# Experts' output rows added to the residual in memory by indirect accumulating transfers, in a two-layer decoder trunk on one core

## The chip, the core and the metric

One core of a Trainium2 chip runs the whole program. Its engines work side by side and meet at semaphores: TensorE (PE in the rows) multiplies matrices, VectorE (DVE), ScalarE (ACT) and GpSimd (POOL) work on tiles, SyncE (SP) only issues transfers, and 16 DMA engines carry all transfers whichever engine issued them. The metric is the device time of one execution in microseconds.

## The reference

Two residual layers over 512 tokens of width 1024, all in float32. Each layer does `x += mixer(rmsnorm(x))` and then `x += moe(rmsnorm(x))`. The part that matters here is the second one:

```
grp_p = softmax(hf @ w_group + b_group);  g_sel = argmax(grp_p);  g_w = grp_p[g_sel]
top_p, top_i = top_k(softmax(logits of group g_sel), 2)
weights = g_w * top_p / sum(top_p)            # two experts of 16 for each token
y = 0
for e in range(16):
    act = silu(hf @ w_gate[e]) * (hf @ w_up[e])     # 1024 -> 512
    y = y + combine[:, e] * (act @ w_down[e])       # 512 -> 1024
x = x + y
```

## The kernel before

The residual `x_sb` stays on the chip as four tiles of 128 tokens (`NT = 4`). After the mixer, the normed rows `h` are stored to memory (`h_rows`), the router picks two experts for each token, and VectorE and TensorE build for each expert the list of its tokens, at most 96 (`CAP`), in `idx`. An expert with more tokens than that would get further blocks; those are behind an `If` that is not taken on these inputs.

The experts run in 16 blocks, one expert each. A block needs three weight matrices of 2 MB each (gate, up, down). They come in through SP's queue into six buffers used in turn; SP issues the load that refills a buffer as soon as TensorE has finished with the matrices in it (`taken`). Every weight matrix is split into a high part (ScalarE, `high`, L903) and a low part (VectorE and for one quarter of `up` GpSimd, `low`, L1861 and L826), and every product is made of three matmuls (`three`, L1141 to L1143). One block in the order in which TensorE does it: `gate` of the next block with the transposes of the current `act` in its middle, the transposes of the rows of the block after next (`rows_T`), `down` of this block, `up` of the next one.

The rows of an expert come by an indirect gather from `h_rows` that GpSimd issues (`next_rows`, L781, after a small copy of the expert's index column, L778). In the loop GpSimd does only that and its quarter of the low parts (`up_low`). When `down` of a block is done, ScalarE copies its 96 output rows out of PSUM into `yb` (L1092) and stores them itself to `y_rows` (L1094). It first waits that the store before has landed, since there is one `yb`.

After block 14, GpSimd waits for the last store and issues eight indirect gathers from `y_rows` (`gather_outputs`, L798), two for each tile of tokens: the row of the token's first expert and that of its second. VectorE adds each, scaled by the router's weight, to `x_sb` (`add_gathered`, L1582). Rows that belong to block 15 or to nobody come from a block of zeros. The rows of block 15 don't go through memory: ScalarE copies them to `y_last` (L1084), TensorE spreads them to token order by a one-hot matrix (`rows_of_last`, L1154, in float32), and VectorE adds them with their weight (`add_last`, L1591). In the first layer these additions lie between the norms, transposes and first projections of the second layer (`norm_steps`); in the second layer they are followed by the store of the result. The order of work on every engine is the order in which the code is written; nothing is scheduled automatically.

## Time and profile before

| what | us |
|---|---|
| median of 3 runs (lowest, highest) | 1260.58 (1257.16, 1261.32) |
| the profiled execution, its own time | 1261.39 |
| its span, from the first to the last instruction | 1259.4 |
| TensorE busy | 1172.0 (93%) |
| VectorE busy | 897.9 (71%) |
| ScalarE busy | 672.3 (53%) |
| GpSimd busy | 195.5 (16%) |
| share of the 16 DMA engines' span on SP's queue, GpSimd's, ScalarE's | 53.9%, 5.3%, 2.6% |

The experts' blocks of the first layer lie between about 357 and 648 us of the span, those of the second between about 951 and 1245 us. The granted TensorE clock is given as a share of full speed. The share of the DMA engines in a window is the time that packets were under way, summed over 16 engines; packets of different queues overlap in it, so it can pass 1.

### The profile page before, as it was taken

To read this page: it belongs to the slowest core of one execution; us is meant where nothing else is said; L and a number is where in the kernel's file an instruction comes from. 1 tells how busy PE (TensorE), PEld (TensorE's weight loads), DVE (VectorE), ACT (ScalarE), POOL (GpSimd) and SP (SyncE) were. 2 spreads that over 40 slices of the span, in tenths; PEclk is the share of its full clock that TensorE was granted. 3 is DMA by queue.
4 is the path that set the end of the run, shared out by engine and by line. 5 is a ranking of instruction groups with operands and counts; after the bars stand their busy time and mean duration, and the time that the engine had idled before them with its cause. 6 is when DMAs were issued, how large, how long until landed. Compare 5 with 4: busy or idle time off the path is not lost.

```text
span 1259.4 us, 16896 instructions
## 1 busy us (share of the span) xinstructions
PE 1172.0 (93%) x5788; PEld 896.8 (71%) x5788; DVE 897.9 (71%) x1221; ACT 672.3 (53%) x842; POOL 195.5 (16%) x158
## 2 busy tenths in 40 slices
PE   5999899999799999999969999999979999999996
PEld 4776578878676777777647688887877677777763
DVE  4646578665578888888876246646657988888886
ACT  4334751133348878878843241132335788788772
POOL 1121000000013222222040000001001222222213
PEclk9999999899889999999999999999979999999998
DMA  6231110113499999999960240113259999999976
GB/s 225 93 90 68 67 64 5 67 70 132 164 330 378 380 391 384 381 383 385 383 235 1 71 139 15 68 67 126 75 213 316 384 377 381 391 384 380 383 287 213
DMA packets 129422, 281.75 MB, mean 224 GB/s; under 512 B 18944, under 2 KB 19456, under 8 KB 129360
## 3 DMA queue, kind: packets, MB, share of 16 engines
q1 hardware_dynamic: 119680, 246.98, 53.9%
q0 software_dynamic: 5888, 20.97, 5.3%
q10 hardware_dynamic: 3792, 12.98, 2.6%
q8 instruction: 37, 0.61, 0.2%
q14 instruction: 25, 0.20, 0.1%
HBM read 262.05 MB, written 18.87 MB: 223 GB/s over the span
## 4 chain that ended last, share of the span: by engine, by line
PE 72%; DVE 17%; ACT 4%; issue 3%; DMA 2%; POOL 1%; DVEq 0%; ACTq 0%; SPq 0%
PE PS L1141 20%; PE PS L1143 20%; PE PS L1142 20%; DVE expert_w_low L1861 4%; PE PS L1245 3%; DVE group_low L1647 2%; PE PS L1375 2%; PE PS L1403 1%; PE PS L1180 1%; PE PS L1355 1%; DVE AT L1746 1%; ACT group_high L927 1%; ACT prob L1032 1%; DVE hT_low L1631 1%; DVE x_sb L1591 1%
## 5 line engine op out<-in xcount | busy, mean ns | idle before, releaser
L1861 DVE TENSOR_TENSOR expert_w_low<-expert_w,weight_high 128x1024 fp32r<-128x1024 f32 x338 | 407.6, 1258 | 71.5 <-ACT weight_high L903 60.5
L903 ACT ACTIVATE weight_high<-expert_w 128x1024 fp32r<-128x1024 f32 x384 | 375.1, 1048 | 56.0 <-PE PS L1143 48.4
L1141 PE MATMUL PS<-weight_high,xgT_high 128*96 128x512 f32 x512 | 204.4, 399 | 2.6 <-DVEq L1871 2.6
L1143 PE MATMUL PS<-weight_high,xgT_low 128*96 128x512 f32 x512 | 203.3, 397 | 0.0
L1142 PE MATMUL PS<-expert_w_low,xgT_high 128*96 128x512 f32 x512 | 202.1, 395 | 0.0
L1141 PE MATMUL PS<-group_high,hT_high 128*128 128x512 f32 x416 | 172.9, 416 | 13.3 <-DVEq L1634 9.0
L1143 PE MATMUL PS<-group_high,hT_low 128*128 128x512 f32 x416 | 165.8, 399 | 0.0
L1142 PE MATMUL PS<-group_low,hT_high 128*128 128x512 f32 x416 | 165.5, 398 | 0.0
L1647 DVE TENSOR_TENSOR group_low<-group_w,group_high 128x1024 fp32r<-128x1024 f32 x68 | 80.6, 1222 | 49.2 <-ACT group_high L927 46.2
L1141 PE MATMUL PS<-weight_high,actT_high 128*96 128x512 f32 x256 | 103.4, 404 | 8.5 <-DVEq L1919 8.5
L1141 PEld LDWEIGHTS PS<-weight_high,xgT_high 128*96 128x96 f32 x512 | 83.3, 163 | 35.9 <-DVEq L1871 2.7
L1143 PEld LDWEIGHTS PS<-weight_high,xgT_low 128*96 128x96 f32 x512 | 83.1, 162 | 36.0
L1142 PEld LDWEIGHTS PS<-expert_w_low,xgT_high 128*96 128x96 f32 x512 | 83.5, 163 | 34.5
L826 POOL TENSOR_TENSOR expert_w_low<-expert_w,weight_high 128x1024 fp32r<-128x1024 f32 x30 | 87.9, 2930 | 100.0 <-ACT weight_high L903 100.0
L1141 PEld LDWEIGHTS PS<-group_high,hT_high 128*128 128x128 f32 x416 | 80.7, 194 | 30.7 <-DVEq L1634 10.6
L1143 PE MATMUL PS<-weight_high,actT_low 128*96 128x512 f32 x256 | 101.2, 395 | 0.0
L1142 PE MATMUL PS<-expert_w_low,actT_high 128*96 128x512 f32 x256 | 100.9, 394 | 0.0
L1143 PEld LDWEIGHTS PS<-group_high,hT_low 128*128 128x128 f32 x416 | 80.1, 193 | 18.0
L1142 PEld LDWEIGHTS PS<-group_low,hT_high 128*128 128x128 f32 x416 | 80.6, 194 | 15.2
L927 ACT ACTIVATE group_high<-group_w 128x1024 fp32r<-128x1024 f32 x68 | 69.5, 1055 | 27.9 <-PE PS L1143 22.0
L790 POOL TENSOR_TENSOR rstd<-rstd,minus_half 128x4 f32<-128x4 f32 x12 | 12.1, 1008 | 371.0 <-DVE rstd L1520 371.0
L1245 PEld LDWEIGHTS PS<-Q,K 128*128 128x128 f32 x512 | 62.1, 195 | 9.8 <-DVE K L1731 4.9
(253 smaller groups left out, 1569.3 us busy)
## 6 DMA issues: line engine op xcount, KB each, us to landing
expert_w<-in_moe_w_gate SPq DMA_DIRECT2D x32, 2048.0 KB, 14.1
expert_w<-in_moe_w_up SPq DMA_DIRECT2D x32, 2048.0 KB, 16.1
expert_w<-in_moe_w_down SPq DMA_DIRECT2D x32, 2048.0 KB, 15.0
group_w<-in_even_w_in SPq DMA_DIRECT2D x6, 2048.0 KB, 7.9
group_w<-in_odd_w_in SPq DMA_DIRECT2D x6, 2048.0 KB, 8.5
y_rows<-yb ACTq DMA_DIRECT2D x30, 384.0 KB, 6.1
group_w<-in_even_w_out SPq DMA_DIRECT2D x2, 2048.0 KB, 7.8
h_rows<-h SPq DMA_DIRECT2D x8, 512.0 KB, 11.2
```

What stands on the lines that cost most here:

```text
L826: pool.tensor_tensor(lo, w, hi.bitcast(F32), ALU.subtract).then_inc(w_lo_pool, 1)
L903: act_(hi, w, ACT.Copy).then_inc(w_hi, 1)
L927: act_(hi, w, ACT.Copy).then_inc(g_hi_ready, 1)
L1032: link(act_(prob[:, i % 2, c, 0:n], PS[:, s0 + c, 0:n], ACT.Exp, scale=DASCALE, bias=nb[:, i % 2, c:c + 1], accum_out=sm[:, i % 2, c:c + 1]))
L1141: pe.matmul(out, ah, bh, start=first, stop=False)
L1142: pe.matmul(out, ah, bl, start=False, stop=False)
L1143: return pe.matmul(out, al, bh, start=False, stop=final)
L1180: ins = pe.transpose(bank(k)[:, c * P:(c + 1) * P], src[:, i, d:d + P], ident[:])
L1245: ins = pe.matmul(out, K[:, c, cols], q, start=True, stop=True)
L1375: ins = pe.matmul(PS[:, 4 + c // 4, c % 4 * CAP:(c % 4 + 1) * CAP], h[:, i, c * P:(c + 1) * P], oh0[:, i], start=i == 0, stop=i == NT - 1)
L1647: tt(lo, w, hi.bitcast(F32), ALU.subtract).then_inc(g_lo_ready, 1)
L1861: tt(lo, w, hi.bitcast(F32), ALU.subtract).then_inc(w_lo, 1)
```

## The change

The rows of experts 0 to 14 are no longer kept by block. A copy of the residual lies in memory (`x_rows`, 512 rows and 96 spare ones). SP stores `x_sb` there, four transfers of 512 KB, between the load of `up` 1 and that of `gate` 2. ScalarE now multiplies by the router's weight while it copies a block's rows out of PSUM (the weights lie in `w_slot`, one for each of the 96 places) and issues no transfer. GpSimd copies the block's column of destination rows (`to_row` into `tocol`) and issues an indirect transfer with `compute_op=add`, which adds the 96 rows of `yb` to their rows of `x_rows`; unused places go to spare rows. It issues each after the one before has landed. When all 15 have landed, SP loads the four tiles of `x_sb` back. The eight gathers and eight VectorE additions at the end of each layer are gone.

So that destinations and weights are known by place, the matmul that builds `idx` gets three times the columns (48 for 16), VectorE prepares two more inputs for it and turns its result into `w_slot` and `to_row` (`slot_lists`, six small operations behind the copy of `idx`). The slot computation of block 0 is gone, and the list of further blocks is computed in blocks 0 and 1 instead of block 13.

For block 15, `down` is multiplied one half of the columns after the other instead of both in turn, ScalarE copies the first half as soon as it is done, and the rows are kept as a high and a low part (`y_hi` by ScalarE, `y_lo` by VectorE); `rows_of_last` multiplies both with the one-hot matrix, which is now float32r.

```diff
-        ybuf = [nc.dram_tensor(f"y_rows{l}", (NB * CAP, D), F32).ap() for l in range(NL)]
+        xbuf = [nc.dram_tensor(f"x_rows{l}", (T + CAP, D), F32).ap() for l in range(NL)]
...
                 expert("down", 0, 3)
                 expert("up", 1, 4)
+                for i in range(NT):
+                    sp.dma_start(xbuf[l][i * P:(i + 1) * P, :], x[:, i]).then_inc(x_stored, 16)
...
+                def load_x_back():
+
+                    sp.wait_ge(y_added, 16 * (NE - 1) * (l + 1))
+                    for i in range(NT):
+                        sp.dma_start(x[:, i], xbuf[l][i * P:(i + 1) * P, :]).then_inc(x_back[i], 16)
+
+                if l + 1 == NL:
+                    load_x_back()
...
                                      ).then_inc(w_loaded[(n + g) % 2], 16)
+                    load_x_back()
...
-            def gather_outputs(l, rows):
-
-                for k in range(2 * NT):
-                    i, c = divmod(k, 2)
-                    if k == 5:
-                        bk.wait_full(pool, ("actT", l), NE - 1)
-                    pool.indirect_dma_start(yg[k][:], None, ybuf[l][0:rows], bass.IndirectOffsetOnAxis(
-                        slot[:, c, i:i + 1], 0)).then_inc(yg_sem[k], 16)
+            def add_rows(l, b, col, n0, done):
+
+                pool.tensor_copy(tocol[:], to_row[:, bass.ds(b, 1)]).then_inc(col, 1)
+                pool.wait_ge(col, n0)
+                pool.sem_inc(add_issued, 1)
+                pool.indirect_dma_start(xbuf[l][:], bass.IndirectOffsetOnAxis(tocol[:], 0), yb[0:CAP, :], None,
+                                        compute_op=ALU.add).then_inc(done, 16)
...
+                def outputs(b):
+
+                    pool.wait_ge(yb_ready, b + (l * (NE - 1) + 1))
+                    if l or not isinstance(b, int) or b:
+                        pool.wait_ge(y_added, b * 16 + 16 * l * (NE - 1))
+                    add_rows(l, b, tocol_ready, b + (l * (NE - 1) + 1), y_added)
+
                 next_rows(2)
                 next_rows(3)
                 up_low(0, 0)
+                pool.wait_ge(x_stored, 16 * NT * (l + 1))
+                pool.wait_ge(zero_stored, 16 * NL)
+                outputs(0)
                 with pool.Fori(0, (NE - 4) // 2) as k:
                     next_rows(k * 2 + 4)
                     up_low(k * 2 + 1, 1)
+                    outputs(k * 2 + 1)
                     next_rows(k * 2 + 5)
                     up_low(k * 2 + 2, 0)
+                    outputs(k * 2 + 2)
                 up_low(NE - 3, 1)
+                outputs(NE - 3)
                 up_low(NE - 2, 0)
+                outputs(NE - 2)
...
-                with pool.If(more < 1):
-                    pool.wait_ge(y_stored, 16 * (NE - 1) * (l + 1))
-                    gather_outputs(l, NE * CAP)
...
                     if last:
-                        bk.wait_full(sc, key, b)
                         for c in range(2):
-                            link(act_(y_last[0:CAP, c * GC:(c + 1) * GC], PS[0:CAP, 2 + c], ACT.Copy))
-                            sc.sem_inc(y_ready, 1)
-                        sc.sem_inc(bk.freed(key), 1)
+                            if c:
+                                bk.wait_full(sc, key, b)
+                            else:
+                                sc.wait_ge(y_half, l + 1)
+                            act_(y_hi[0:CAP, c * GC:(c + 1) * GC], PS[0:CAP, 2 + c], ACT.Copy).then_inc(y_hi_ready, 1)
                         return
 
                     if l or not is_int or b:
-                        sc.wait_ge(y_stored, b * 16 + 16 * l * (NE - 1))
+                        sc.wait_ge(y_added, b * 16 + 16 * l * (NE - 1))
                     bk.wait_full(sc, key, b)
-                    link(act_(yb[0:CAP].rearrange("p (c n) -> p c n", c=2), PS[0:CAP, 2:4], ACT.Copy))
+                    link(act_(yb[0:CAP].rearrange("p (c n) -> p c n", c=2), PS[0:CAP, 2:4], ACT.Copy,
+                              scale=w_slot[:, bass.ds(b, 1)]))
                     sc.sem_inc(bk.freed(key), 1)
-                    sc.dma_start(ybuf[l][bass.ds(b * CAP, CAP), :], yb[0:CAP, :]).then_inc(y_stored, 16)
+                    sc.sem_inc(yb_ready, 1)
                     if is_int and b == NE - 2:
                         high(LAST)
...
-                for c in range(2):
-                    if i == 0:
-                        pe.wait_ge(y_ready, 2 * l + c + 1)
-                    ins = pe.matmul(PS[:, bk.uses[key][0] + c], lastT[:, i * P:(i + 1) * P],
-                                    y_last[0:CAP, c * GC:(c + 1) * GC], start=True, stop=True)
+                for part, of, ready in ((0, y_hi, y_hi_ready), (1, y_lo, y_lo_ready)):
+                    for c in range(2):
+                        if i == 0:
+                            pe.wait_ge(ready, 2 * l + c + 1)
+                        ins = pe.matmul(PS[:, bk.uses[key][0] + c], lastT[:, i * P:(i + 1) * P],
+                                        of[0:CAP, c * GC:(c + 1) * GC], start=part == 0, stop=part == 1)
                 ins.then_inc(bk.filled(key), 1)
...
-                    ins = pe.matmul(bank(key)[0:CAP, 0:NE], ohj[:, k], rt["tok"][:, c, i], start=k == 0, stop=k == 2 * NT - 1)
+                        pe.wait_ge(w_lists, l + 1)
+                    ins = pe.matmul(bank(key)[0:CAP, 0:3 * NE], ohj[:, k], rt["tok"][:, c, i].rearrange("p a n -> p (a n)"),
+                                    start=k == 0, stop=k == 2 * NT - 1)
                 ins.then_inc(bk.filled(key), 1)
...
-                    for k in range(DE // P):
-                        wait_low(p0, b0, k)
-                        for c in range(2):
-                            ins = three(PS[0:CAP, 2 + c], ((actTh[:, k], actTl[:, k]),
-                                                           (hi[:, 2 * k + c], lo[:, 2 * k + c])),
-                                        k == 0, k == DE // P - 1)
+                    ks = range(DE // P)
+                    for k, c in [(k, c) for c in range(2) for k in ks] if last else [(k, c) for k in ks for c in range(2)]:
+                        if c == 0:
+                            wait_low(p0, b0, k)
+                        ins = three(PS[0:CAP, 2 + c], ((actTh[:, k], actTl[:, k]),
+                                                       (hi[:, 2 * k + c], lo[:, 2 * k + c])),
+                                    k == 0, k == DE // P - 1)
+                        if last and (k, c) == (DE // P - 1, 0):
+                            ins.then_inc(y_half, 1)
                     ins.then_inc(bk.filled(key), 1)
                     if not last:
...
-            def add_gathered(l, i):
-
-                for c in range(2):
-                    k = 2 * i + c
-                    ve.wait_ge(yg_sem[k], 16 * (l + 1))
-                    if c:
-                        ve.wait_ge(x_new, x_count(l, "x", i) - 1)
-                    stt(x[:, i], yg[k][:], rt["wt"][:, c, i:i + 1], x[:, i], ALU.mult, ALU.add).then_inc(x_new, 1)
-
             def add_last(l, i):
 
                 key = ("P", l, i)
                 bk.wait_full(ve, key)
-                ve.wait_ge(x_new, x_count(l, "x", i))
+                ve.wait_ge(x_back[i], 16 * (l + 1))
                 xs = x[:, i].rearrange("p (c n) -> p c n", c=2)
                 b = bk.uses[key][0]
...
+                def slot_lists(z, n, done):
+
+                    to_row_f = r["tA"].rearrange("p c i e -> p (c i e)")[0:CAP]
+                    done(cp(w_slot[:, 0:n], z[0:CAP, n:2 * n]))
+                    done(ts(to_row_f[:, 0:n], z[0:CAP, 2 * n:3 * n], -1.0, 1.0, ALU.mult, ALU.add))
+                    done(ts(to_row_f[:, 0:n], to_row_f[:, 0:n], tok_id[0:CAP, 0:1], None, ALU.mult))
+                    done(stt(to_row_f[:, 0:n], z[0:CAP, 2 * n:3 * n], -float(T), to_row_f[:, 0:n], ALU.mult, ALU.add))
+                    done(tt(to_row_f[:, 0:n], to_row_f[:, 0:n], z[0:CAP, 0:n], ALU.add))
+                    done(ts(to_row[:, 0:n], to_row_f[:, 0:n], float(T), None, ALU.add))
...
+                    if last:
+                        for c in range(2):
+                            ve.wait_ge(y_hi_ready, 2 * l + c + 1)
+                            cols = slice(c * GC, (c + 1) * GC)
+                            link(tt(y_lo[0:CAP, cols], PS[0:CAP, 2 + c], y_hi[0:CAP, cols].bitcast(F32), ALU.subtract))
+                            ve.sem_inc(y_lo_ready, 1)
+                        ve.sem_inc(bk.freed(("down", l)), 1)
...
-                        slots()
-                    if is_int and b == NE - 3:
-                        further()
+                        further_owned()
+                    if is_int and b == 1:
+                        further_experts()
 
...
+                link(tt(r["tok"][:, :, :, 1], r["OH"], r["wt"].unsqueeze(3).broadcast_to(both), ALU.mult))
+                link(cp(r["tok"][:, :, :, 2], r["OH"]))
+                ve.sem_inc(w_lists, 1)
```

GpSimd's queue in the expert loop, one block, before. `xg` are the rows gathered for a block, `expert_w_low` the quarter of the low part; the ISA and REGISTER_ALU rows are waits and address arithmetic.

```order
L778 ISA
L778 COPY idxcol<-idx 96x1
L779 REGISTER_ALU
L781 DMA xg<-h_rows,idxcol 96x1024
L825 ISA
L826 TENSOR_TENSOR expert_w_low_194<-expert_w_188,weight_high 128x1024
L56 REGISTER_ALU
```

The same block now:

```order
L794 ISA
L794 COPY idxcol<-idx 96x1
L795 REGISTER_ALU
L797 DMA xg<-h_rows,idxcol 96x1024
L840 ISA
L841 TENSOR_TENSOR expert_w_low_188<-expert_w_182,weight_high 128x1024
L845 REGISTER_ALU
L847 REGISTER_ALU
L810 ISA
L810 COPY tocol<-to_row 96x1
L813 DMA x_rows<-yb,tocol 608x1024
```

A copy and a second indirect transfer stand behind the low part, and the gather of the next block stands behind both. (The 608 rows are the whole of `x_rows`; 96 of them are written.)

SP's queue at the start of the first layer's experts, before:

```order
L670 DMA expert_w_189<-in_moe_w_gate 128x8x512
L689 DMA h_rows<-h 128x1024 x4
L670 DMA expert_w_190<-in_moe_w_down 128x4x1024
L670 DMA expert_w_191<-in_moe_w_up 128x8x512
L670 DMA expert_w_192<-in_moe_w_gate 128x8x512
L670 DMA expert_w_187<-in_moe_w_down 128x4x1024
```

And now:

```order
L673 DMA expert_w_183<-in_moe_w_gate 128x8x512
L692 DMA h_rows<-h 128x1024 x4
L673 DMA expert_w_184<-in_moe_w_down 128x4x1024
L673 DMA expert_w_185<-in_moe_w_up 128x8x512
L697 DMA x_rows<-x_sb 128x1024 x4
L673 DMA expert_w_186<-in_moe_w_gate 128x8x512
L673 DMA expert_w_181<-in_moe_w_down 128x4x1024
```

The four stores of the residual stand ahead of the load of `gate` 2 and of every weight load behind it.

SP's queue at the boundary of the layers, before: the loads of the second layer's projection groups follow each other.

```order
L733 DMA group_w_51<-in_odd_w_in 128x8x512
L733 DMA group_w_50<-in_odd_w_in 128x8x512
L609 DMA group_w_51<-in_odd_w_in 128x8x512
L609 DMA group_w_50<-in_odd_w_in 128x8x512
L615 DMA norm_weight<-in_ffn_norm 128x1024
```

And now:

```order
L748 DMA group_w_51<-in_odd_w_in 128x8x512
L748 DMA group_w_50<-in_odd_w_in 128x8x512
L739 DMA x_sb<-x_rows 128x1024 x4
L612 DMA group_w_51<-in_odd_w_in 128x8x512
L612 DMA group_w_50<-in_odd_w_in 128x8x512
```

The residual is loaded back behind two groups of 2 MB and ahead of the rest.

## Rows read from the trace of the kernel before

**Rows 1.** Windows: busy us of each engine, granted clock, DMA share, GB/s.
```profile
core 0: us, PE busy (x) PEld busy (x) DVE busy (x) ACT busy (x) POOL busy (x), PEclk, DMA share, GB/s
356.00:374.00 18.00, 16.85 (x77) 12.04 (x78) 15.50 (x28) 8.86 (x11) 3.15 (x3) 0.91 0.87 294
...
500.00:518.00 18.00, 18.00 (x88) 12.77 (x87) 15.92 (x15) 14.44 (x17) 5.26 (x3) 1.00 1.04 384
...
650.00:680.00 30.00, 22.43 (x87) 15.02 (x85) 24.64 (x28) 12.61 (x20) 4.34 (x6) 0.89 0.16 55
```

**Rows 2.** SP's weight loads in the timeline: start, us to issue.
```profile
376.95 0.37 SPq L670 DMA_DIRECT2D expert_w<-in_moe_w_gate  x1
...
590.03 5.26 SPq L670 DMA_DIRECT2D expert_w<-in_moe_w_gate  x1
...
601.62 3.18 SPq L670 DMA_DIRECT2D expert_w<-in_moe_w_up  x1
```

**Rows 3.** Landing of the load of 376.95, of 590.03 and of 601.62.
```profile
DMA to landing us min/median/max: 10.9/10.9/10.9
...
DMA to landing us min/median/max: 21.0/21.0/21.0
...
DMA to landing us min/median/max: 20.0/20.0/20.1
```

**Rows 4.** ScalarE in the timeline: high parts of those weights, and `yb`.
```profile
401.67 3.90 ACT L903 ACTIVATE weight_high<-expert_w 128x1024 fp32r<-128x1024 f32 x4 [1.57 <-PE PS L1143]
...
599.81 1.00 ACT L1092 ACTIVATE yb<-PS 96x1024 f32<-96x1024 f32 x1
...
613.66 3.90 ACT L903 ACTIVATE weight_high<-expert_w 128x1024 fp32r<-128x1024 f32 x4 [0.83 <-PE PS L1143]
617.48 1.00 ACT L1092 ACTIVATE yb<-PS 96x1024 f32<-96x1024 f32 x1
...
625.90 3.90 ACT L903 ACTIVATE weight_high<-expert_w 128x1024 fp32r<-128x1024 f32 x4 [0.19 <-ACT ex L1056]
```

**Rows 5.** DMA queues from 410 to 590 us: packets, MB, share of 16 engines.
```profile
q1 hardware_dynamic: 25549, 60.93, 91.0%
q0 software_dynamic: 1120, 3.93, 7.2%
q10 hardware_dynamic: 1210, 4.24, 5.8%
```

**Rows 6.** The page's part 6: KB of one, us to landing.
```profile
y_rows<-yb ACTq DMA_DIRECT2D x30, 384.0 KB, 6.1
...
xg<-h_rows,idxcol POOLq DMA_INDIRECT x28, 7.8
```

**Rows 7.** GpSimd in the timeline: a block's index copy and its gather.
```profile
367.80 0.80 POOL L778 COPY idxcol<-idx 96x1 int32<-96x1 int32 x1 [8.52 <-PE PS L1403]
...
369.41 0.94 POOL L781 DMA_INDIRECT xg<-h_rows,idxcol  x1 [0.80 <-POOL idxcol L778]
```

**Rows 8.** A small VectorE operation behind `idx`, in the timeline.
```profile
361.91 0.17 DVE L1961 TENSOR_TENSOR r_ein<-r_off,iota_free 128x16 f32<-128x16 f32 x1
```

**Rows 9.** VectorE in the timeline at the boundary of the layers.
```profile
648.91 2.68 DVE L1582 SCALAR_TENSOR_TENSOR x_sb<-yg,r_wt,x_sb 128x1024 f32<-128x1024 f32 x2 [0.81 <-DMA yg<-y_rows,slot]
651.51 1.28 DVE L1591 SCALAR_TENSOR_TENSOR x_sb<-PS,r_w_last,x_sb 128x1024 f32<-128x1024 f32 x1
...
664.95 2.67 DVE L1582 SCALAR_TENSOR_TENSOR x_sb<-yg,r_wt,x_sb 128x1024 f32<-128x1024 f32 x2
...
673.05 2.67 DVE L1582 SCALAR_TENSOR_TENSOR x_sb<-yg,r_wt,x_sb 128x1024 f32<-128x1024 f32 x2
```

**Rows 10.** The end of the program in the timeline.
```profile
1243.77 1.30 ACT L1084 ACTIVATE y_last<-PS 96x512 f32<-96x512 f32 x2 [8.24 <-PE PS L1143]
...
1247.34 1.28 DVE L1591 SCALAR_TENSOR_TENSOR x_sb<-PS,r_w_last,x_sb 128x1024 f32<-128x1024 f32 x1
...
1254.71 1.28 DVE L1591 SCALAR_TENSOR_TENSOR x_sb<-PS,r_w_last,x_sb 128x1024 f32<-128x1024 f32 x1 [0.31 <-DVEq L1592]
```

More of the change, by code:

```diff
@@ L107, in build @@
     NBC = 32
-    NEVER = (NE - 1) * CAP
     FULLS = T // CAP
+    OV_LISTS = 11
     GC = 512
@@ L202, in norm_steps @@
         halves = [("half", *k[1:]) for k in u]
-        x, stat, h, hT = ([(kind, n, i) for i in range(NT)] for kind in ("x", "stat", "h", "hT"))
+        stat, h, hT = ([(kind, n, i) for i in range(NT)] for kind in ("stat", "h", "hT"))
         own = [("split", n // 2, 0, q) for q in range(4)]
@@ L356, in build @@
         whi = ar("weight_high", 64, [P, 2, KD, GC], F32R)
-        yg = [at(f"yg{k}", [P, D], F32, o) for k, o in enumerate(
-            [arena + (48 + 4 * k) * KB for k in range(4)] + [ring + 48 * KB, ring + 52 * KB, arena + 68 * KB, arena + 72 * KB])]
-        y_last = ar("y_last", 64, [P, D])
+        zero_rows = ar("zero_rows", 64, [P, D])
+        y_hi, y_lo = ar("y_last_high", 64, [P, D], F32R), ar("y_last_low", 68, [P, D], F32R)
         yb = at("yb", [P, D], F32, ring + 48 * KB)
@@ L445, in build @@
         ov_y = [sem(f"further_outputs{l}") for l in range(NL)]
-        ov_stored = [sem(f"further_stored{l}") for l in range(NL)]
+        ov_added = [sem(f"further_added{l}") for l in range(NL)]
         ov_oh = [sem(f"further_onehots{l}") for l in range(NL)]
@@ L1471, in _ @@
                     pe.wait_ge(bk.freed(("down", l)), bk.uses[("down", l)][1] + NE - 1)
-                    pe.wait_ge(ov_oh[l], 4 * NT)
-                    for k in range(2 * NT):
-                        ins = pe.matmul(PS[0:CAP, 0, 0:NBC], ohj[:, k], ohb[:, k], start=k == 0, stop=k == 2 * NT - 1)
-                    ins.then_inc(ov_pe[l], 1)
+                    for what in range(3):
+                        pe.wait_ge(ov_oh[l], 2 * NT * (what + 2))
+                        for k in range(2 * NT):
+                            ins = pe.matmul(PS[0:CAP, 0, what * NBC:(what + 1) * NBC], ohj[:, k], ohb[:, k], start=k == 0,
+                                            stop=k == 2 * NT - 1)
+                        ins.then_inc(ov_pe[l], 1)
                     with pe.Fori(0, NX) as b:
@@ L1500, in _ @@
                         pe.wait_ge(ov_act[l], b * 4 + 4)
-            for kind, i in sums[NL - 1]:
-                if kind == "p":
-                    rows_of_last(NL - 1, i)
+            for i in range(NT):
+                rows_of_last(NL - 1, i)
         @block.vector
@@ L1980, in _ @@
                 with ve.If(more > 0):
+                    in_turn = Chain(ve, ov_idx[l])
+                    for of, by in (("bc", "b"), ("jc", "j")):
+                        in_turn(tt(r["tA"], r["OH"], r[by].unsqueeze(1).broadcast_to(both), ALU.mult))
+                        in_turn(red(r[of], r["tA"], AX, ALU.add))
                     for k in range(2 * NT):
@@ L1983, in _ @@
                         ts(ohj[:, k], iota_f[:, 0:CAP], r["jc"][:, c, i:i + 1], None, ALU.is_equal).then_inc(ov_oh[l], 1)
-                        ts(ohb[:, k], iota_f[:, 0:NBC], r["bc"][:, c, i:i + 1], tok_id[:, i:i + 1],
-                           ALU.is_equal, ALU.mult).then_inc(ov_oh[l], 1)
-                    ve.wait_ge(ov_pe[l], 1)
-                    cp(idx[:], PS[0:CAP, 0, 0:NBC]).then_inc(ov_idx[l], 1)
+                    for what in range(3):
+                        if what:
+                            ve.wait_ge(ov_pe[l], what)
+                        for k in range(2 * NT):
+                            c, i = divmod(k, NT)
+                            by = (tok_id[:, i:i + 1], r["wt"][:, c, i:i + 1], ones[:, 0:1])[what]
+                            ts(ohb[:, k], iota_f[:, 0:NBC], r["bc"][:, c, i:i + 1], by,
+                               ALU.is_equal, ALU.mult).then_inc(ov_oh[l], 1)
+                    ve.wait_ge(ov_pe[l], 3)
+                    ve.wait_ge(y_added, 16 * (NE - 1) * (l + 1))
+                    in_turn(cp(idx[:], PS[0:CAP, 0, 0:NBC]))
+                    slot_lists(PS[0:CAP, 0], NBC, in_turn)
+                    assert in_turn.n == OV_LISTS
                     with ve.Fori(0, NX) as b:
                         ve.wait_ge(ov_act[l], b * 4 + 2)
-                        ve.wait_ge(ov_pe[l], b * 4 + 3)
+                        ve.wait_ge(ov_pe[l], b * 4 + 5)
                         tt(act[0:CAP], PS[0:CAP, 1, :], ex[0:CAP], ALU.mult).then_inc(ov_ve[l], 1)
-            for kind, i in sums[NL - 1]:
-                (add_gathered if kind == "x" else add_last)(NL - 1, i)
+            for i in range(NT):
+                add_last(NL - 1, i)
 _INS = ['x', 'attn_norm', 'ffn_norm', 'even_w_in', 'even_w_out', 'hg_lb_logits', 'hg_o_norm', 'da_q_norm',
```

114 lines of the change are left out of this document (56 added, 58 removed).

## The prediction, made blind

> **What bounds the kernel now.** I began with the busy time by stretches. In the experts' blocks TensorE is busy without a gap at full clock (18.00 of 18.00 us, 1.00), VectorE for 15.92 us of 18, GpSimd for 5.26 [rows 1]. So TensorE sets the pace, and one block takes the time between two copies into `yb`, 617.48 - 599.81 = 17.67 us [rows 4]. The same row has a second full column: the DMA share is 1.04, at 384 GB/s. What matters for this change is whether the DMA engines merely keep up or already fall behind. For that I read SP's loads, their landings and ScalarE's first use of the weights. The `gate` load issued at 376.95 us lands 10.9 us later, at 387.85, and is first read at 401.67: 13.8 us to spare [rows 2 to 4]. The `gate` load of 590.03 needs 21.0 us, lands at 611.0 and is read at 613.66: 2.6 us to spare. The `up` load of 601.62 lands at 621.6 and is read at 625.90: 4.3 us. Over the twelve blocks between, the loads lost some 11 us on TensorE, 0.9 a block. The DMA engines are over-asked, and the layer ends just before that shows.
>
> The queues' shares give the same from another side. From 410 to 590 us [rows 5], SP's queue had 91.0% of 180 us for 60.93 MB, which is 29.05 loads of 2.097 MB: 5.64 us of all 16 engines for one load. GpSimd's had 7.2% for 3.93 MB, ten gathers: 1.30 us each. ScalarE's had 5.8% for 4.24 MB, 10.8 stores of `yb`: 0.97 us each. A block asks for 3 x 5.64 + 1.30 + 0.97 = 19.19 us, and 1.04 us of it pass in a microsecond: 18.45 us. Against 17.67 that is 0.78 us lost a block, near the 0.9 above.
>
> **The change in the blocks.** The store of `yb` (0.97) goes, an indirect add of the same 96 rows comes. No row shows an add that reads its destination. From below: it costs what the store costs, 0.97, if the second read is free. From above: two gathers and a store, 3.57, if reading a scattered row costs a gather's 1.30 and the add delays the packet by as much again. The near rows are twice the store (1.94, a second read at the store's price) and store plus gather (2.27). I take 2.1 between them. It adds 1.13 us, over 1.04 that is 1.09 us a block.
>
> The Trainium skill speaks against this change here (Collectives: The Full Stack, "The bandwidth ceiling: the fold count and why AG ≠ RS ≠ AR"): a transfer that adds is slower than a copy not by the adding but because it reads two sources through the same read ring, which halves the rate. By that rule the add would be 1.94 us and the forecast below 1274; no row of this trace shows it.
>
> The stores of the residual are 2.1 MB, one load's 5.64/1.04 = 5.4 us, on SP's queue ahead of `gate` 2 and everything behind it. Just there the engines have a hole: share 0.87 for 1.04 over 18 us [rows 1] is 2.9 us. Net 2.5 us of lag.
>
> When does it show? `up` 15 lands behind 14 adds: 14 x 1.09 + 2.5 = 17.8 us later than now, with 4.3 us to spare. TensorE then starts the end of the experts 13.5 us later. Taken from the other end: the loads lose 0.78 + 1.09 = 1.9 us a block, the 13.8 us to spare, less 2.5, are gone after six blocks, and for the eight or so behind them a block takes 19.5 us, 1.9 x 7 = 13. The second layer does the same with the same numbers. Two layers: 27 us.
>
> Other edits in the blocks. GpSimd gets a copy (0.80) and an issue (0.94) more a block [rows 7]; with 5.26 of 18 busy it has the room, and both come when it otherwise waits. Behind them in its queue stands the gather for a later block, which is released only by the next transposes, later than `yb`. ScalarE's wait for the previous add is new in kind only: issued 1.7 us after `yb` is ready and landing like a gather (7.8, where the store takes 6.1) [rows 6], it is done some 8 us before ScalarE asks. Behind that wait stand the high parts of `down`, so an add that took over 15 us would hold TensorE. Weighting in the copy replaces a plain copy of the same shape: nothing. ScalarE loses an issue it had time for. VectorE's six operations behind `idx` at 0.17 each [rows 8] push the low parts of `up` 0 by some 1.3 us; they lie under the 24 matmuls of `gate` 0, and what leaks is swallowed later, where the blocks wait for loads anyway. The moved lists and the missing slots cancel.
>
> **The change at the ends.** Boundary of the layers [rows 9]: VectorE is busy 24.64 of the 30 us there [rows 1], and its eight additions of gathered rows go. Those at 664.95 and 673.05 (2.67 each, 5.3 us) stand in the chain between norms. The one at 648.91 holds the first `add_last` (651.51) by some 1.3 us; now the end of block 15 does: the first half of `y_hi` is copied early, the second still waits for the last matmul, a subtraction and four fast matmuls follow. So the gain is at most 6.6 us. TensorE has 7.6 us of idle time in those 30 [rows 1], part of it before the first transposes, so it takes over as the bound near the end of the stretch: I take 5. The load back must not become the late one: `yb` 14 plus 1.7 plus about 8 plus a load of 512 KB comes 3 us or so before the first `add_last`.
>
> End of the program [rows 10]: from the first `add_last` (1247.34) to the end of the last (1255.99) are 8.65 us, with two gathered additions between; four alone, at 1.28 and some 0.27 of waits each as between the last two, are 6.2. With 1.3 from the earlier start: 3.7 us. Nothing else is in the DMA queues there, so the load back lands in time. Together the ends give 9 us.
>
> **Sum.** 27 - 9 = 18 on 1261.39 us (span 1259.4 plus 2.0 around it): 1279.4. The profiled execution is 0.8 above the median of the runs, so 1278.6; I say 1278.5.
>
> **Rivals.**
> A, the add is nearly free for the engines (faster). If the second read hides behind the write, the add costs the store's 0.97, and the blocks keep 17.67 us: the x stores' 2.5 us fit into the 2.6 to spare. Then 1260.6 - 9 = 1252. For it: the packets of different queues overlap already (share over 1), and a wait for memory may leave the engine to others. Against it: 384 GB/s at a steady share is a limit of moved bytes, and the second read moves 393 KB more. It decides below an add of 1.44 us: there the extra is 0.45 a block, a layer loses 14 x 0.45 + 2.5 - 4.3 = 4.5, and two layers the 9 that the ends give. Within 0.3% of no change is an extra of 0.31 to 0.59.
> B, the add is dear: 3.57 us adds 2.5 a block; 14 x 2.5 + 2.5 - 4.3 = 33 a layer, 66 less 9: 1318. For it: GpSimd's packets are dearer than ScalarE's for the same bytes (1.30 to 0.97). [...]
> C, the load back becomes the wait at the boundary: behind two group loads on SP's queue and an add that lands after 12 us in the crowd, it costs 3 to 6 us there and the ends give 4 for 9: 1283.
> D, the change doesn't move the traffic it seems to: the adds queue, and lie in the hole at the boundary. The wait for the previous add forbids it, at most one is open. No chance given.
>
> **Chances.** Forecast 0.50 (own range 1268 to 1292; the second read at the store's price alone, 1274, is half of it), A 0.25, the stretch between A and the forecast 0.10, B 0.09, C 0.06. Range: from A's end, 1251, to 1304, which leaves B out. 0.3% is 3.8 us, about what a measurement of this kernel can tell from no change. Faster: A and 0.02 of the stretch, 0.27. Within: 0.06 of the stretch. Slower: 0.50, 0.09, 0.06 and 0.02 of the stretch, 0.67.
>
> **What would show it.** Right: GpSimd's queue takes some 3.4 us of all engines a block where it and ScalarE's took 2.27; landings of weight loads stop growing, and gaps of TensorE and ScalarE appear from about block 6 that end on a DMA of `expert_w`; `yb` comes every 19.5 us there; the granted clock may dip behind such gaps. VectorE's `x_sb` rows at the boundary are four. Wrong: blocks of 17.67 us to the end with landings at or under 21 us (then A), or ScalarE waiting for the add rather than for weights.

## The result, and the profile after

| | before | after |
|---|---|---|
| median, beside each other | 1259.3 us (7 runs) | 1268.24 us (1262.93 to 1272.15, 7 runs) |
| ratio, 95% interval | 1 | 1.0057 (1.0038 to 1.0075) |
| profiled execution, its span | 1261.39, 1259.4 | 1264.82, 1263.1 |
| again, beside other kernels | 1259.60 | 1269.94, ratio 1.0077 (1.0046 to 1.0107) |

Slower by 9 us between the medians, 7 by the ratio. The sign and the range of the forecast hold; its size, 18, is twice what came. The times of either kernel scatter: here the changed kernel's do more, but those of before spread over 7 to 12 us in the sets measured later. The changed kernel's profiled executions lie in the lower half of its times, so I take sizes in one stretch from profiles and totals from medians.

First the stretches that answer to [rows 1] (busy us of each engine, granted clock, DMA share, GB/s) and the queues of [rows 5].

```profile
356.00:374.00 18.00, 16.58 (x82) 11.85 (x83) 16.66 (x33) 9.23 (x11) 2.57 (x3) 1.00 1.04 366
500.00:518.00 18.00, 18.00 (x87) 12.84 (x86) 15.68 (x16) 14.38 (x16) 7.50 (x5) 1.00 1.04 364
554.00:572.00 18.00, 17.53 (x80) 11.99 (x78) 13.77 (x14) 12.76 (x15) 5.62 (x5) 1.00 1.04 365
650.00:680.00 30.00, 21.13 (x88) 15.77 (x87) 19.35 (x22) 13.41 (x21) 1.69 (x3) 0.83 0.22 82
```
```profile
q1 hardware_dynamic: 23852, 57.66, 86.2%
q0 software_dynamic: 2240, 7.87, 18.1%
```

The hole of 356 to 374 us is filled by the residual's stores. From there on the share is the 1.04 of before, yet only 364 GB/s pass for 384: the bytes that an add reads at its destination don't count as moved (ten adds show the 3.93 MB of ten stores), their time does. GpSimd's queue takes 18.1% of 180 us for ten gathers and ten adds, 3.26 us a pair; less the gather's 1.30 an add is 1.96 us of all engines. That is twice the store's 0.97, as by the Trainium skill's rule of two reads (Collectives: The Full Stack, "The bandwidth ceiling: the fold count and why AG ≠ RS ≠ AR"), which the page states for the adds of a collective. The trace agrees with it for one core's indirect transfer. My 2.1 was 0.14 too dear.

ScalarE answers to [rows 4], the landings to [rows 3]: the loads are `gate` 2 (issued at 375.87), `gate` 15 (597.22) and `up` 15 (609.90; 23.0 us to landing).

```profile
510.87 1.10 ACT L1121 ACTIVATE yb<-PS,w_slot 96x1024 f32<-96x1024 f32 x1
513.12 3.90 ACT L930 ACTIVATE weight_high<-expert_w 128x1024 fp32r<-128x1024 f32 x4 [1.15 <-DMA expert_w<-in_moe_w_down]
...
525.75 3.90 ACT L930 ACTIVATE weight_high<-expert_w 128x1024 fp32r<-128x1024 f32 x4 [1.78 <-DMA expert_w<-in_moe_w_gate]
529.56 1.09 ACT L1121 ACTIVATE yb<-PS,w_slot 96x1024 f32<-96x1024 f32 x1
...
546.75 3.91 ACT L930 ACTIVATE weight_high<-expert_w 128x1024 fp32r<-128x1024 f32 x4 [4.07 <-DMA expert_w<-in_moe_w_gate]
550.56 1.09 ACT L1121 ACTIVATE yb<-PS,w_slot 96x1024 f32<-96x1024 f32 x1
...
622.48 3.90 ACT L930 ACTIVATE weight_high<-expert_w 128x1024 fp32r<-128x1024 f32 x4 [2.44 <-DMA expert_w<-in_moe_w_gate]
```
```profile
DMA to landing us min/median/max: 13.2/13.2/13.2
...
DMA to landing us min/median/max: 25.2/25.2/25.2
...
DMA to landing us min/median/max: 23.0/23.0/23.0
```

ScalarE waits for weights for the first time at 513 us, behind the copy of block 7 where about block 6 was forecast. From there `yb` comes after 18.69, 21.00, 19.29, 19.02 and 19.77 us (19.5 forecast, for some seven blocks and not five); the last two follow after 17.65 and 12.78 us, where before took 17.67 and 15.73. `gate` 15 lands at 622.4 us, is read at 622.48 and held ScalarE for 2.44 us: 8.8 us later than before's 613.66.

The ends, which answer to [rows 9] and [rows 10]: VectorE's four additions of block 15's rows and the last norm at the boundary, and the four at the end of the program.

```profile
656.57 1.28 DVE L1617 SCALAR_TENSOR_TENSOR x_sb<-PS,r_w_last,x_sb 128x1024 f32<-128x1024 f32 x1 [1.82 <-issue]
...
671.55 1.28 DVE L1617 SCALAR_TENSOR_TENSOR x_sb<-PS,r_w_last,x_sb 128x1024 f32<-128x1024 f32 x1 [1.45 <-PE PS L1182]
...
680.98 1.28 DVE L1640 SCALAR_TENSOR_TENSOR h<-x_sb,x_rstd,norm_weight 128x1024 f32<-128x1024 f32 x1 [0.66 <-POOL x_rstd L806]
```
```profile
1253.49 1.28 DVE L1617 SCALAR_TENSOR_TENSOR x_sb<-PS,r_w_last,x_sb 128x1024 f32<-128x1024 f32 x1 [1.20 <-PE PS L1182]
...
1258.67 1.28 DVE L1617 SCALAR_TENSOR_TENSOR x_sb<-PS,r_w_last,x_sb 128x1024 f32<-128x1024 f32 x1 [0.32 <-PE PS L1182]
```

Cut at the copies into `yb` of blocks 0 and 14 in both layers, a span falls into three parts. "Ends" are from the copy of block 14 to the last norm of the boundary, and to the last addition of the program.

| us of the profiled execution | before | after | plain_rows (below) |
|---|---|---|---|
| blocks 0 to 14, two layers | 492.8 | 505.4 | 487.1 |
| ends, two layers | 76.4 | 66.6 | 70.2 |
| the rest (mixers, router, first block) | 690.2 | 691.2 | 696.0 |

For before the four `yb` are 387.07, 633.21, 980.98 and 1227.65; after 386.67, 639.07, 983.63 and 1236.59. The ends gave 9.8 us where 9 were forecast (plain_rows' are longer in a stretch of lower clock, last section). The blocks took 12.6 where 27 were. So the question is where half of the blocks' loss went.

### The profile page after: what moved, and what is told of

Same layout as the page of the kernel before. It is cut to its first block, busy times and chain, and to the rows that moved or that the text cites. A ratio compares the mean times of both kernels' runs of the same rounds, so it can differ in the third digit from the quotient of the medians.

```text
span 1263.1 us, 17009 instructions
## 1 busy us (share of the span) xinstructions
PE 1165.2 (92%) x5788; PEld 890.2 (70%) x5788; DVE 871.0 (69%) x1211; ACT 674.7 (53%) x842; POOL 239.1 (19%) x202
## 4 chain that ended last, share of the span: by engine, by line
PE 57%; DVE 16%; DMA 10%; SPq 7%; ACT 5%; issue 4%; POOL 1%; DVEq 0%; ACTq 0%; POOLq 0%
PE PS L1168 16%; PE PS L1170 15%; PE PS L1169 15%; DMA expert_w<-in_moe_w_gate 8%; SPq L673 7%; DVE expert_w_low L1885 4%; PE PS L1273 2%; DVE group_low L1671 2%; PE PS L1403 2%; PE PS L1208 1%; DMA xg<-h_rows,idxcol 1%; DVE AT L1770 1%; PE PS L1433 1%; ACT group_high L955 1%; ACT prob L1060 1%
## 5 line engine op out<-in xcount | busy, mean ns | idle before, releaser
L1885 DVE TENSOR_TENSOR expert_w_low<-expert_w,weight_high 128x1024 fp32r<-128x1024 f32 x338 | 398.8, 1234 | 96.0 <-ACT weight_high L930 83.9
L806 POOL TENSOR_TENSOR rstd<-rstd,minus_half 128x4 f32<-128x4 f32 x12 | 12.1, 1008 | 372.5 <-DVE rstd L1555 372.5
L1273 PEld LDWEIGHTS PS<-Q,K 128*128 128x128 f32 x512 | 61.0, 192 | 11.3 <-DVE K L1755 6.5
## 6 DMA issues: line engine op xcount, KB each, us to landing
expert_w<-in_moe_w_gate SPq DMA_DIRECT2D x32, 2048.0 KB, 19.6
```

Source lines behind the costliest of these rows:

```text
L1273: ins = pe.matmul(out, K[:, c, cols], q, start=True, stop=True)
L1885: tt(lo, w, hi.bitcast(F32), ALU.subtract).then_inc(w_lo, 1)
```

## The experiments

Theory 1: the adds' second read takes DMA engines that are already over-asked. Rivals: the indirect transfers themselves, the residual's stores, a wait of GpSimd or ScalarE. All ratios are to a before of the same set (medians 1259.6 to 1261.5 us), with 95% intervals.

**plain_rows.** The sum is left out.
```diff
-  ... yb[0:CAP, :], None, compute_op=ALU.add)
+  ... yb[0:CAP, :], None)
```


> The changed kernel, but the transfer of a block writes its 96 rows by the same indirect destinations without adding (the residual's rows are overwritten: the sum is left out). Everything else, the load of the residual and the ends too, stays. Theory 1 (the add's second read of 393 KB loads DMA engines that are already over-asked): GpSimd's queue takes 1.0 to 1.3 us of all engines less a block (about 2.3 in place of 3.26), the blocks keep 17.67 us almost to the end of each layer, and the ends' gain of about 10 us stays: 1248 to 1254 us. Rival 1 (the indirect transfer itself, its descriptors and GpSimd's issue, costs the time, not the second read): the time stays within 4 us of the changed kernel's 1268. Rival 2 (the stores of the residual cost it, 2.1 MB a layer): stays at 1265 to 1269 too, with the landings of the weights growing by no more than before a block.

1252.41 us, 0.9932 (0.9911 to 0.9952). GpSimd's queue now took 2.27 us a block:

```profile
q1 hardware_dynamic: 25515, 61.29, 91.5%
q0 software_dynamic: 2240, 7.87, 12.6%
```

Without the adding the change is 8 us faster than before; the adding costs 16 (0.9932 to 1.0057), 18.2 in the blocks of the profiles. Theory 1 stands, rivals 1 and 2 fall. The same stream of weights shows it, from the landing of `gate` 2 to that of `gate` 15: the MB of before, of after and of plain_rows.

```profile
DMA packets 34217, 85.89 MB, mean 385 GB/s; under 512 B 976, under 2 KB 976, under 8 KB 34209
```
```profile
DMA packets 34055, 85.23 MB, mean 365 GB/s; under 512 B 976, under 2 KB 976, under 8 KB 34047
```
```profile
DMA packets 34047, 85.20 MB, mean 384 GB/s; under 512 B 976, under 2 KB 976, under 8 KB 34039
```

They took 223.2 us (387.85 to 611.0), 233.3 (389.07 to 622.4) and 221.9 (391.3 to 613.2). Between after and plain_rows are 11.4 us for thirteen adds, 0.88 each, near the 0.95 that 0.99 over 1.04 would be.

**one_more_store and half_a_store_more.** Before, with each block's rows (or half of their columns) stored once more.
```diff
   sc.dma_start(ybuf[l][...], yb[0:CAP, :]).then_inc(y_stored, 16)
+  sc.dma_start(spare[l][...], yb[0:CAP, :]).then_inc(spare_stored, 16)
```


> The kernel before, and each block's rows are stored a second time, to rows that nobody reads: 0.97 us more of all 16 engines a block on ScalarE's queue, so 0.93 us a block, 13.1 us at the last weights of a layer, nothing indirect and no work at GpSimd. Theory 1 with ScalarE's lead over TensorE counted as slack (4.3 us to ScalarE's use and some 2.9 us behind it): TensorE ends the experts 5.9 us later in each layer, 1259 + 12 = 1271 us. Theory 1 as forecast (slack 4.3 alone): 8.8 a layer, 1277. Rival (only the adding or the indirect writing costs, direct stores are hidden): within 3 us of before, 1257 to 1262.

1288.44 us, 1.0223 (1.0199 to 1.0248): 28 over before, where the two readings gave 12 and 17. Blocks 516.8 us, 24 more than before; 10.2 and 9.2 of them lie ahead of the copy of block 13, 2.95 and 1.55 in the step from there to the copy of block 14.

> one_more_store with half the bytes: each block's first 512 columns stored once more (196 KB). Slope from one_more_store: weights 14 to 16 us later at the end of a layer, so 7 to 8 here, less the 2.6 to 4.3 us to spare: 3.5 to 5.5 us a layer, 7 to 11 over before. If the extra were hidden below some size (a real slack larger than I read): under 4. If the number of transfers counts and not their bytes: over 20.

1273.19 us, 1.0096 (1.0066 to 1.0126). Blocks 500.1, 7.3 more, inside what was expected; the median's 12 to 14 is above it. The half adds 13 x 0.485/1.04 = 6.1 us a layer to the stream, and 3.9 and 3.1 came ahead of the copy of block 13: 2.2 and 3.0 are hidden, near the 2.6 that `gate` 15 had to spare. The whole store adds 12.1, and with the 10.2 and 9.2 above 1.9 and 2.9 are hidden, the same again.

**rows_written_twice.** plain_rows with a second indirect write, to spare memory.
```diff
+  pool.indirect_dma_start(spare[l][:], bass.IndirectOffsetOnAxis(tocol[:], 0), yb[0:CAP, :], None)
```


> plain_rows (the same indirect destinations, no adding) with a second such transfer of the same 96 rows to spare memory: in place of the add's second read of 393 KB a second write of 393 KB, 0.97 us of all engines each in the queues' shares. Both have the stores of the residual and the lists in blocks 0 and 1. If a microsecond of queue share is worth the same whatever it does, the time is the changed kernel's, 1268 (16 over plain_rows). If a second write is dearer for the loads than a second read, as one_more_store against before (28 us) makes it look, 1276 to 1284. Rival (one_more_store was dear because VectorE's lists still stood in block 13 and its transfers were issued by ScalarE): 1266 to 1271.

1269.48 us, 1.0071 (1.0045 to 1.0097); blocks 507.0, queue 0 at 18.0%. A second write costs what the second read does: for the kernel this queue time is worth the same whether it reads or writes. Nor did one_more_store lose more by it ahead of the copy of block 13, 10.2 and 9.2 us in the two layers, where the changed kernel lost 9.4 and 9.8 against plain_rows. Most of the rest of its 28 us lies behind: 4.5 in block 13, where TensorE waits 2.98 us for `actT_low` (see The lists) and then runs at a lower clock, and 4.2 in the ends (80.6 for 76.4).

```profile
639.41 0.74 PE L1147 MATMUL PS<-weight_high,actT_high 128*96 128x512 f32 x1 [2.98 <-DVEq L1925]
640.00:650.00 10.00, 10.00 (x34) 6.76 (x33) 6.36 (x4) 2.75 (x4) 2.37 (x1) 0.74 1.05 389
```

The 0.74 is a mean of the window: the matmuls follow each other every 0.43 us until 645 us and every 0.23 from there on. Before has 1.00 at the same place, behind its wait of 2.23 us. Why the one clock fell and the other didn't, no run shows.

**residual_stores_before.** Before, with the stores of the residual to memory that nobody reads.
```diff
   expert("up", 1, 4)
+  for i in range(NT):
+      sp.dma_start(spare[l][...], x[:, i]).then_inc(x_stored, 16)
```


> The kernel before, with the stores of the residual (2.1 MB a layer, on SP's queue ahead of gate 2) as in the change, to memory that nobody reads. The forecast: 2.5 us later weights for all of the layer, which fit into the 2.6 us to spare, so no time: within 1.5 us of before. Rival 2 (the stores are a part of the loss): 2 to 5 us slower.

1262.85 us, 1.0016 (0.9998 to 1.0034); blocks 492.8, as before to 0.1 us. The stores alone fit into the slack.

**The lists.** With the landings explained, TensorE was still early: high parts 8.8 us late at `gate` 15, but only 5.65 at `down` 15 (640.37 for 634.72). VectorE and TensorE of before show why, in block 13:

```profile
620.42 0.43 DVE L1900 TENSOR_TENSOR r_ein<-iota_free,r_off 128x256 f32<-128x256 f32 x1 [0.24 <-DVE act L1882]
...
622.92 0.17 DVE L1906 CAST eid<-r_eidf 128x16 int32<-128x16 f32 x1
623.24 3.50 DVE L1861 TENSOR_TENSOR expert_w_low<-expert_w,weight_high 128x1024 fp32r<-128x1024 f32 x3
626.66 0.55 DVE L1917 TENSOR_TENSOR actT_low<-PS,actT_high 128x384 fp32r<-128x384 f32 x1
```
```profile
627.32 0.48 PE L1141 MATMUL PS<-weight_high,actT_high 128*96 128x512 f32 x1 [2.23 <-DVEq L1919]
```

Seven operations of the list of further experts hold `actT_low`, and TensorE stands still for 2.23 us. The change moves them to blocks 0 and 1 in two parts, where each costs 0.24 to 0.29 us. In plain_rows the last two `yb` of a layer are 13.27 us apart, in before 15.73.

> The kernel before, with one edit that the change also makes: VectorE computes the list of further experts (seven small operations, 2.7 us, from r_ein to eid) in block 1 and no longer in block 13. In the trace of before they stand at 620.42 to 623.09 us between `act` and the last three low parts, and TensorE is idle for 2.23 us at 627.32; in plain_rows neither is there. Theory 2 (this stall is a gain of the change that the forecast set at nothing, and it explains why TensorE ended the experts only 5.65 us later although its weights came 7.8 us later): 2.2 us a layer, so 4.4 us faster than before, 1255 us. Rival (ScalarE runs some 3 us ahead of TensorE, that lead was the missing slack, and the stall is filled by the next wait anyway): within 1.5 us of before.

1263.29 us, 1.0015 (0.9999 to 1.0031): no gain. A badly made test: all seven in block 1 stretched that block to 19.30 us (20.79 in the second layer), and what was won behind block 13 (again 13.27) was lost there. Its trace shows the stall and its price in both places, its time decides nothing.

> The changed kernel with the same seven operations moved back to block 13. Theory 2: the last weights come just in time there (they land at 639.8 us and are used at 640.4), so TensorE waits for VectorE behind block 13 as it did before: 2 to 4 us more for the two layers, 1270 to 1273 us. Rival (the wait for weights covers the lists): within 1.5 us of the changed kernel's 1268.

1277.05 us, 1.0112 (1.0082 to 1.0142), more than expected: 7 over the changed kernel by the first of its ratios (1.0057), 4 by the second (1.0077). Blocks 513.3 for 505.4. TensorE:

```profile
635.43 0.48 PE L1168 MATMUL PS<-weight_high,actT_high 128*96 128x512 f32 x1 [3.07 <-DVEq L1947]
```

The changed kernel waits there 0.31. So the move of the lists is worth 2 to 4 us a layer to it; in the second layer a part of that is clock (0.83 from 1240 to 1250 us).

**lists_in_gaps_before.** Before, with slots and lists in VectorE's idle time of blocks 0, 1 and 2.
```diff
   rows_T(b + 2, par)
+  if is_int and b < 3:
+      (slots, further_owned, further_experts)[b]()
   low(GATE + 3, b, par)
```


> The kernel before, with VectorE's lists (slots, and the list of further experts in two parts) put in blocks 0, 1 and 2 between the low part of the gathered rows and the low parts of gate, where VectorE has 1.2 to 1.7 us of idle time a block. lists_early_before put all seven operations between act and the low parts of up in block 1: that block took 19.30 us for 17.66, and the 2.46 us gained behind block 13 (13.27 for 15.73 us between the last two copies into yb) were lost again. Theory 2 (the list in block 13 costs TensorE 2.5 us a layer, the slots in block 0 another 0.7): 3.2 a layer, 6.4 us under before, about 1254.5. Rival (these times are taken up by later waits): within 2 us of before.

1258.30 us, 0.9972 (0.9957 to 0.9987): half of what was expected, yet faster than both kernels. Blocks 489.3, 3.5 less. The slots gained nothing (block 0 kept 18.41 us), and the last part stretched its block by 0.55.

**new_tail_before.** The same with the change's three steps for block 15 (`down` by halves, `y_hi` and `y_lo`, fast matmuls).

> lists_in_gaps_before, and the change's way with the rows of block 15: down in two halves, y in a high and a low part, the rows spread by fast matmuls. The residual is still summed by VectorE from gathered rows and no add goes through memory. Theory 1 (what is good in the change needs no adds): the block of before from the weights of down 15 to the end of the y copies took 14.3 us, the changed kernel's 13.7, and the first fast matmuls spare about 2 us; 1 to 2 us a layer, so 1251 to 1253 us and faster than both kernels. Rival (VectorE's additions hold the ends, so the tail gains nothing): the time of lists_in_gaps_before.

1274.24 us, 1.0098 (1.0074 to 1.0123): far off, the other way. VectorE:

```profile
646.92 0.69 DVE L1938 TENSOR_TENSOR y_last_low<-PS,y_last_high 96x512 fp32r<-96x512 f32 x1 [5.29 <-ACT y_last_high L1091]
649.70 0.69 DVE L1938 TENSOR_TENSOR y_last_low<-PS,y_last_high 96x512 fp32r<-96x512 f32 x1 [2.10 <-ACT y_last_high L1091]
651.75 5.28 DVE L1592 SCALAR_TENSOR_TENSOR x_sb<-yg,r_wt,x_sb 128x1024 f32<-128x1024 f32 x4 [1.36 <-issue]
656.95 1.28 DVE L1601 SCALAR_TENSOR_TENSOR x_sb<-PS,r_w_last,x_sb 128x1024 f32<-128x1024 f32 x1
```

`y_lo` waits in VectorE's queue for the last matmuls, and the four gathered additions, which before lay under those matmuls (644.56 to 651.6), come behind it. Counted from the copy of block 14, the first `add_last` stands at 23.9 us for 19.6 in lists_in_gaps_before, and at 26.1 for 19.4 in the second layer. The ends take 88.4 us for 77.4, 11 of the 16 us between the two kernels, and a part of that may be the clock (0.55 for 0.86 from 660 to 670 us); the other 5 lie outside blocks and ends (694.4 for 689.5), and nothing here places them. The new tail is cheap only because the change takes these additions away.

**Cheaper loads.** contiguous_before and contiguous_after load a partition's rows in one piece and let TensorE read with a stride; cheap_loads_after and its mate let VectorE write `h` and `act` in the new order; cheap_gate_up_after does it for `gate` and `up` alone, with the lists in VectorE's gaps of blocks 1 and 2.
```diff
-  ...rearrange("a (k p) n -> p (a k) n", p=P)
+  ...rearrange("a (p k) n -> p (a k) n", p=P)
```


> The kernel before with each expert's matrix loaded so that a partition gets 8 (down: 4) neighbouring rows, 16 KB in one piece, where it now gets 8 pieces of 2 KB; the transposes of the gathered rows and of the activations take every eighth (fourth) column to match, so the result is the same. Theory 1 (the DMA engines are over-asked before too, hidden by the slack): a load takes less of the engines, the landings don't grow along a layer, and the time stays at 1255 to 1262 because TensorE sets the pace; it is slower only if the strided transposes cost TensorE time. Rival (the size of the pieces does not matter to the engines): landings grow as before.

> The changed kernel with the weights loaded in pieces of 16 KB as in contiguous_before. Theory 1 (the change is slower because its adds take the DMA engines past what TensorE's pace leaves): with cheaper loads the blocks hold 17.67 us to the end and only the gain of the ends is left, 1248 to 1253 us, faster than both kernels. Rival 1 (the add's own latency, GpSimd or the waits on it hold the blocks): stays at 1264 to 1272. Rival 2 (large pieces are no cheaper for the engines): stays there too, with landings growing as in the changed kernel.

1281.32 us, 1.0168 (1.0140 to 1.0196), and 1271.22, 1.0091 (1.0066 to 1.0116). Both above what was expected, for a reason of TensorE's: 64 matmuls with a strided operand took 15.59 us (in contiguous_after) for 9.79, and a block 17.98 for 17.67.

```profile
342.37 15.59 PE L1403 MATMUL PS<-first_onehot,h 128*128 128x96 f32 x64 [1.64 <-DVEq L1872]
```

But the pair answers the question: a load took 5.33 us of all engines (88.2% of 180 us for 29.76 loads in contiguous_before), contiguous_after kept its 17.98 us in all blocks but two of the first layer, and there the change is faster, by 10 us. The slower pace of TensorE helps in that, since the loads get more time.

> The changed kernel with the weights loaded in pieces of 16 KB (down 8 KB) as in contiguous_after, but the order of the columns is made by VectorE as it writes h and act, so that TensorE reads nothing with a stride (contiguous_after lost 0.31 us a block in strided transposes, and 5.7 us a layer in the matmuls with the first one-hot matrix, 15.54 for 9.81). Loads cost 5.34 us of all engines for 5.64. Theory 1: a block asks 19.2/1.015 = 18.9 us for 19.33, so weights fall back 1.25 us a block for 1.66; the last ones come some 5 us a layer earlier than in the changed kernel, 1256 to 1260 us. Rival (the add's latency or GpSimd holds the blocks): 1265 to 1270.

1259.01 us, 0.9986 (0.9967 to 1.0006): as theory 1 has it, 9 under the changed kernel. Blocks 494.1 for 505.4. The test moves one thing more: SP spends 0.33 us on the issue of a `gate` load, where in the changed kernel it is 1.92 in the median and up to 11.13 (plain_rows 0.37, up to 4.75). Whether a long issue costs time by itself, no run separates.

> The kernel before with the lists in block 1 and the cheap loads of cheap_loads_after. Theory 1: before's loads still landed in time (2.6 us to spare), so cheap loads change nothing by themselves: the time of lists_early_before, about 1255 us, with landings that grow less. If it is clearly faster than lists_early_before, the loads did cost time before; if slower, VectorE's strided reads cost it.

1267.83 us, 1.0048 (1.0029 to 1.0067), where 1255 was expected: cheaper loads gain before nothing, and strided reads cost VectorE (`act` 1.07 us for 0.68).

> The changed kernel with cheap loads for gate and up alone (act keeps its order; in cheap_loads_after its product took 1.07 us for 0.68 and blocks 0 and 1 18.3 us each), and the lists of further experts in VectorE's gaps of blocks 1 and 2. Theory 1: a block asks about 19.1 us for 19.45 (by bytes over rate), the first blocks take 17.7, so 1254 to 1258 us. Rival: not under cheap_loads_after's 1259.

1260.53 us, 1.0003 (0.9983 to 1.0022), a miss: blocks 495.3, no better than with all three cheap.

> The changed kernel once more, beside the two others, since its profiled execution (span 1263.1) lay at the low end of its times (1263 to 1272): about 1268 us, ratio to before 1.004 to 1.0075; a profile nearer the median shows in which stretch the scatter of some 5 us lies. Theory 1 (blocks bound by the DMA engines) puts it in the blocks of the experts; a rival puts it at the ends, in TensorE's clock.

1269.94 us. Its profile (span 1264.5) was again low: blocks 504.5, ends 66.6, rest 693.4. Blocks and ends repeat within 1 us. The higher times go with TensorE's mean granted clock: in these six executions it is 0.971 to 0.973 at 1265.7 to 1267.5 us and 0.964 to 0.967 at 1272.4 to 1273.2, and before has 0.975 at its fastest, 1256.97, and 0.966 at its slowest, 1268.56. In which stretch it is lost stays open, since there is no profile of a high one.

## Why the prediction was right or wrong

- **What bounds the kernel.** Right: DMA engines over-asked at the same 1.04, hidden by slack. What the change adds to them decides its time, as plain_rows (-16 us) and the cheap loads (-9) show.
- **An add at 2.1 us.** Nearly: 1.96. What it added to the stream of loads is less: 0.88 a block against plain_rows and 0.78 against before ((233.3 - 223.2) / 13), for 1.09.
- **"`up` 15 lands behind 14 adds: 14 x 1.09 + 2.5 = 17.8 us later than now, with 4.3 us to spare."** This is the step that failed in size, by both of its terms. The load landed at 632.9 for 621.6, 11.3 later: 13 x 0.78 + 1.2. The load that binds is `gate` 15, with 2.6 to spare and thirteen adds between it and `gate` 2: 10.2 + 1.2 = 11.4 later, less 2.6 is the 8.8 by which ScalarE was late. 1.2 and not 2.5 is what the stores left at `gate` 2, whose load was issued 1.1 us earlier in this execution. For a layer 13.5 were forecast, 8.8 came. Seen by blocks, the 19.5 us were right, but five blocks took them and not seven.
- **"The moved lists and the missing slots cancel."** Wrong: I counted operations and not where they stood. In block 13 they held TensorE for 2.23 us; in blocks 0 and 1 they cost 0.5 together, and the missing slots gave 0.7. plain_rows' blocks are 5.7 us under before, and that is the rest of the gap: 27 forecast; 18.2 of adding less 5.7 is the 12.6 measured.
- **Other edits in the blocks.** Right: ScalarE never waited for an add, and TensorE waited once in each layer for a gather, 0.61 and 0.3 us.
- **The ends, 9 us.** Right in sum, 9.8. At the boundary 4.8 (copy of block 14 to last norm) for 5; at the end 5.0 for 3.7, of which 2.4 lie before the last copy of `y`. There the granted clock was 0.87 before (1230 to 1240 us) and 1.00 after, which the sum had not in it.
- **Rivals.** A fell with the price of the add, though its 1252 is what plain_rows gives. B and C fell: 1.96 us, and the load back, issued at 649.3 us and landed 4 to 6 us later, can have held the first addition by some 0.6 us and not by 3 to 6 (it waits 1.82 us behind `y_lo` at the boundary, 1.20 at the end of the program).
- **18 or 9.** By the parts of the profile +12.6, -9.8 and +1.0 give 3.7; the medians give 9, the ratio 7. The two profiled executions that I have of the changed kernel are both low, so some 3 to 5 us are in no part of this table, and how much of them belongs to the blocks is not shown.

## What to carry over

When queues of weights run with the DMA engines full, price every added transfer in engine time, reads at the destination included, and count how many of them lie ahead of the load that binds first, not the last one. Then look at each moved handful of small operations in the row where it stands: 2.7 us of them cost 0.5 us in the gaps of two blocks and 2.2 us of TensorE in front of the operand it waits for. And a part that looks good by itself may live on what its change removed, as the new tail did.

## What was not expected of the hardware

- An add from SBUF to memory took twice a plain write in queue share (1.96 and 0.97 us of all engines for 393 KB), and a second plain write cost the same time as the second read (1269.48 and 1269.94 us).
- Weight loads in pieces of 16 KB took 5.33 us of all engines for 5.64 in pieces of 2 KB, but a gather beside them landed after 12.1 us for 7.9.
- A strided operand slowed TensorE's matmuls (15.59 us for 9.79) and its transposes (271 ns for 245), and VectorE's product (1.07 us for 0.68).
- TensorE's granted clock fell at the ends of layers in some executions: 0.66 at 640 to 650 us in plain_rows (the row below) and 1.00 in the changed kernel, after 14 us in which TensorE was busy 12.55 and 13.69. The last block took 17.8 us there for 15.0.

```profile
640.00:650.00 10.00, 8.83 (x25) 5.66 (x25) 1.64 (x3) 1.10 (x3) 0.00 (x0) 0.66 0.59 216
```
